# Experts' weights of a mixture layer: single 2 MB tiles from expert 12 on, in place of 4 MB pairs

### Which function is being tuned?

```python
D_MODEL, N_EXPERTS, TOP_K, D_FF = 1024, 32, 4, 1024
...
    logits = h.astype(jnp.float32) @ w_router.astype(jnp.float32) + b_router.astype(jnp.float32)
    top_val, top_idx = lax.top_k(logits, TOP_K)
    gates = jax.nn.softmax(top_val, axis=-1).astype(h.dtype)
...
        gu = xb @ w_gate_up[e] + b_gate_up[e]
        gl, up = jnp.split(gu, 2, axis=-1)
        gl = jnp.minimum(gl, SWIGLU_LIMIT)
        up = jnp.clip(up, -SWIGLU_LIMIT, SWIGLU_LIMIT)
        act = gl * jax.nn.sigmoid(SWIGLU_ALPHA * gl) * (up + 1.0)
        return act @ w_down[e] + b_down[e]
...
    return jnp.einsum('tkd,tk->td', y, gates)
```

### What does the change do?

The condition `singles` says which positions of the stream move alone. It begins to hold at position 72 (expert 12, part 0) in place of position 186 (expert 31, part 0). The loads, the counts on which they wait and the counts on which TensorE waits all follow from it; nothing else changes.

```diff
-        singles = lambda at: at < 2 * PARTS or at >= PARTS * (E - 1)
+        singles = lambda at: at < 2 * PARTS or at >= PARTS * (MID - 1)
```

### What did one profiled run look like?

The page is one execution under the profiler, slowest core; times in us unless marked ns, Lnnn a source line. Parts: engine busy times, 40 slices in busy tenths (PEclk is TensorE's granted clock), DMA queues, the critical chain, the costliest instruction groups (busy, mean ns, idle before and its releaser), DMA issues.

```text
span 1517.9 us, 17703 instructions
## 1 busy us (share of the span) xinstructions
PE 1396.4 (92%) x6783; PEld 763.1 (50%) x6783; DVE 610.1 (40%) x1604; ACT 298.3 (20%) x691; POOL 64.0 (4%) x68
## 2 busy tenths in 40 slices
PE   6999999999999979999899987989998898898896
PEld 3888888876777753343333332334333333233332
DVE  2566976968733453345233311212221221122124
ACT  2425311111340222111111110111111011111111
POOL 0000001204000110000000000000000000000000
PEclk8999999998999979999999998999999999999997
DMA  9634343132654939999999999999999999999990
GB/s 390 266 111 162 116 153 112 56 124 99 270 223 160 375 122 421 430 433 430 429 428 431 433 428 431 429 432 417 393 431 430 430 432 429 430 432 430 429 422 36
DMA packets 27762, 494.62 MB, mean 326 GB/s; under 512 B 5592, under 2 KB 6360, under 8 KB 9248
## 3 DMA queue, kind: packets, MB, share of 16 engines
q1 hardware_dynamic: 23376, 486.52, 76.3%
q0 software_dynamic: 2528, 4.33, 0.8%
q10 hardware_dynamic: 1776, 2.65, 0.5%
HBM read 489.88 MB, written 8.45 MB: 328 GB/s over the span
## 4 chain that ended last, share of the span: by engine, by line
PE 35%; DMA 26%; DVE 1%; issue 1%; ACT 0%; SPq 0%; DVEq 0%; ACTq 0%
PE ps L988 17%; DMA work<-experts_dram 10%; DMA ring<-experts_dram 10%; PE ps L996 9%; DMA spare<-experts_dram 6%; PE ps L973 3%; PE ps L1062 2%; PE ps L1002 1%; PE ps L1082 1%; PE ps L983 1%; PE ps L956 1%; PE ps L1134 1%; PE ps L967 0%; DVE yacc L1987 0%; DVE yacc L2191 0%
## 5 line engine op out<-in xcount | busy, mean ns | idle before, releaser
L988 PE MATMUL ps<-ring,XT 128*64 128x512 f32 x992 | 233.8, 621 | 37.5 <-DMA ring<-experts_dram 26.3
L2109 DVE TENSOR_TENSOR hT<-ps,btab 128x256 f32<-128x256 f32 (+1 forms) x64 | 27.7, 433 | 471.2 <-PE ps L1002 471.0
L577 PE MATMUL ps<-hT,ring 128*128 128x264 f32 x768 | 191.7, 398 | 1.8 <-DMA ring<-mix_dram 1.8
L988 PEld LDWEIGHTS ps<-ring,XT 128*64 128x64 f32 x992 | 72.8, 141 | 180.8 <-issue 148.0
L577 PEld LDWEIGHTS ps<-hT,ring 128*128 128x128 f32 x768 | 142.7, 193 | 24.2 <-DMA ring<-mix_dram 1.9
L988 PE MATMUL ps<-work,XT 128*64 128x512 f32 x512 | 116.1, 600 | 15.2 <-DMA work<-experts_dram 15.2
L1987 DVE TENSOR_TENSOR yacc<-yacc,ps 128x264 f32<-128x264 f32 x136 | 58.3, 429 | 165.2 <-PE ps L973 163.9
L988 PE MATMUL ps<-spare,XT 128*64 128x512 f32 x480 | 110.3, 608 | 12.1 <-DMA spare<-experts_dram 12.1
L996 PE MATMUL ps<-ring,AT 128*64 128x512 f32 x512 | 116.9, 598 | 0.5 <-DMA ring<-experts_dram 0.5
L1606 DVE SCALAR_TENSOR_TENSOR cvT<-uP,pv,cvT 128x256 f32<-128x256 f32 x240 | 104.0, 501 | 0.0
L973 PE MATMUL ps<-row,yw 128*128 128x264 f32 (+1 forms) x272 | 84.8, 427 | 6.7 <-DVE slot_gate L1979 3.1
(11 more groups left out here) (471 smaller groups left out, 1581.9 us busy)
## 6 DMA issues: line engine op xcount, KB each, us to landing
ring<-experts_dram SPq DMA_DIRECT2D x44, 4096.0 KB, 29.4
work<-experts_dram SPq DMA_DIRECT2D x22, 4096.0 KB, 29.2
spare<-experts_dram SPq DMA_DIRECT2D x21, 4096.0 KB, 29.9
ring<-mix_dram SPq DMA_DIRECT2D x32, 2048.0 KB, 7.9
ring<-experts_dram SPq DMA_DIRECT2D x8, 2048.0 KB, 9.1
spare<-experts_dram SPq DMA_DIRECT2D x6, 2048.0 KB, 15.7
work<-experts_dram SPq DMA_DIRECT2D x4, 2048.0 KB, 29.2
ring<-sdn_dram SPq DMA_DIRECT2D x2, 2048.0 KB, 7.8
```

The costliest lines, as they stand in the source:

```text
L577: mm = pe.matmul(ps[:, n % 2, 0:NT], ring[:, PLACE[j], k, (n % CPB) * P:(n % CPB + 1) * P], hT[:, k, :], start=(k == 0), stop=(k == KD - 1))
L988: mm = pe.matmul(ps[CAP * h:CAP * (h + 1), j, :], x, w[:, h * UW + (k % 4) * 512:h * UW + (k % 4 + 1) * 512], start=(k == 0), stop=(k == K ...
L2109: dve.tensor_tensor(glu, turned_in[0], bias(0), ALU.add).then_inc(chain, 1)
```

### How long did it take before?

| | us |
|---|---|
| median of 3 runs | 1517.56 |
| lowest, highest | 1515.43, 1518.59 |
| the profiled execution, its time | 1520.02 |
| the profiled execution, its span | 1517.9 |
| TensorE (PE) busy | 1396.4 (92%) |
| VectorE (DVE) busy | 610.1 (40%) |
| ScalarE (ACT) busy | 298.3 (20%) |
| transfers: total, mean rate | 494.62 MB, 326 GB/s |

### What happened to the run time?

Run time stayed within half a per cent, up by 0.33%.

The kernel after takes 1521.72 us (median of 9 runs, 1515.42 to 1524.5) beside 1517.56 us for the kernel before (9 runs on the same chip, 1514.95 to 1519.07). The medians differ by 4.2 us. The ratio is 1.0033, 95% interval 1.0017 to 1.0049, which is 5.0 us, between 2.6 and 7.4: slower, clear of the noise.

The account below looks back on a forecast made before the run. Weight transfers were taken to set the pace from about 600 us until the last weights arrive. From 1517.6 us, minus 4.0 for the dip, plus 0.5 for doubled issues, came 1514.1 us, range 1510.5 to 1519.0.

Parts of the forecast that it names:

- the dip: Weights' queue behind expert 16, nearly run dry: 257 GB/s in place of 430 from 1060 to 1070 us, a 4.0 us loss.
- the price of single tiles: Half-size tiles from expert 12 on: no price seen, as expert 31's singles ran at 426 GB/s, the weights' queue at 425.
- The 0.5 us for the doubled issues: Loads moved as single tiles: 0.5 us allowed, as an estimate, for issuing twice as many.
- its rival: Experts 12 to 30: singles 1% slower, 5.2 us, dip half closed, 1520.8 us; chance 0.10 of slower by over 0.2%.
- The gain at the dip: Behind expert 16: first single asked for at about 1055.8 us, before the queue runs dry, covering the dip; 4.0 us gained.
- All of the dip reaches the end: Behind expert 16 to the kernel's end: the full 4.0 us shortens the time, since TensorE waits for weights again.

### Why was the prediction wrong?

The prediction said 1514.1 us (1510.5 to 1519.0), faster by over 0.2% with a chance of one half; measured were 1521.72 us beside 1517.56, a ratio of 1.0033 (1.0017 to 1.0049), which is slower by 2.6 to 7.4 us.

**Main cause.** A pair (4 MB in one transfer) brings each partition one piece of 32 KB, a single tile (2 MB) one of 16 KB, and each piece costs the stage about 9 ns of a DMA engine's time beside its bytes. From 1100 to 1400 us the weights' queue moved 126.70 MB in place of 127.63, at a full DMA share, in a stage where TensorE waits for weights to the end. The 239 MB of experts 12 to 30 take 565.9 us at the 422.3 GB/s after and 561.8 us at the 425.4 before: 4.1 us, 0.22 for each expert. With pairs kept as they were but made of two 16 KB pieces, the queue moved 126.73 MB and the kernel took 1524.45 us, ratio 1.0052 (there 29 experts pay); with four 8 KB pieces 124.78 MB and 1532.93 us, ratio 1.0093. Neither the doubled number of transfers nor the order of reading in DRAM plays a part: twice the transfers at equal pieces gave 126.70 against 126.73 MB, and single tiles read as one run of 2 MB gave 126.67.

What arrives later can be counted in each profiled execution, from the first transfer of the experts' loads in order (at about 565 us) to the end of the last wait for weights (907.56 us in the kernel before):

| kernel | experts with 16 KB in place of 32 KB | by 0.22 us each | measured | time, by its ratio |
|---|---|---|---|---|
| after | 19 | 4.1, less the dip | 3.1 | 5.0 (2.6 to 7.4) |
| after, and pairs of two pieces before expert 12 | 29 | 6.3, less the dip | 5.5 | 5.3 (2.4 to 8.3) |
| pairs of two pieces throughout | 29 | 6.3 | 6.5 | 7.9 (5.0 to 10.8) |
| after, but pairs for experts 16 to 18 | 16 | 3.5, and a deeper dip | 6.1 | 3.5 (1.2 to 5.6) |

All in us more than the kernel before, each a single execution except the last column.

**The step that failed** is the price of single tiles, put at nothing ("I see no price there"). It set the 426 GB/s of a 20 us stretch, all traffic counted, against the 425 GB/s of the weights' queue alone over 300 us. The price to be found was 0.7%. Of the 8.5 MB that move in 20 us, 0.7% are 0.06 MB, four pieces of 16 KB, and as many fall in or out at the ends of such a stretch. No stretch of the profile before ran on 16 KB pieces alone for long, so the honest term was "unknown, up to 1%", or 5 us. The 0.5 us for the doubled issues, an estimate, is not borne out either: twice as many transfers at equal pieces moved the same. A real price was in the prediction as its rival (1% slower, 5.2 us, 1520.8 us), and it is the one that came, at 0.7%; the rows of the profile before gave no ground for holding a slower kernel to one chance in ten.

**The gain at the dip** was right in its mechanism and mis-sized. Expert 16 holds its parts long, so the queue ran dry behind it; with single tiles the first one behind it is asked for at 1051.42 us, before the queue runs dry, and 1060 to 1070 us run at 428 GB/s in place of 257. But the term of 4.0 us was the idle time averaged over 16 DMA engines, while a tile has arrived only when the slowest has brought its part. The share fell from 0.72 to 0.11 over the six microseconds before the new request, so by these shares the slowest was idle for about two at most (no run measures the engines one by one). With single tiles for experts 16 to 18 alone the time between two like waits on either side of the dip and the rest fell by 0.8 us, the time just behind it by 2.35, and the kernel took 1517.28 us, ratio 1.0006 (0.9988 to 1.0024). In the kernel after, from the wait that ends at about 997 us to the one at about 1177, it took 180.89 us in place of 180.96; six experts with singles at about 0.2 us each should have made that longer by 1.3, so the closed dip brought about 1.4; counted from the first transfer to the last wait it is 4.1 less 3.1, or 1.0.

**"All of the dip reaches the end"** held in the kernel after, for what there was. From about 997 us to the arrival of the same pair of expert 30 it took 449.22 us after (996.63 to 1445.85) and 447.37 before (996.46 to 1443.83): 1.9 us more, dip included. The last wait for weights ended at 1476.13 us in place of 1473.68. With single tiles for experts 16 to 18 alone it did not hold: the 0.8 us were gone by the last stretch, because the matmuls behind the wait at 1440.91 us came at a lower granted clock (0.83 from 1440 to 1450 us, eight of them in 3.44 us in place of 1.94) and TensorE did not wait for weights again. From there its own work set the time.

**What stays open.** The 3.1 us that the weights came later lie in the measured 2.6 to 7.4 us, near its lower end. What there may be beyond them is not shown. The candidate is the half clock of the last stretch, which costs 5.9 us when it comes (44.2 against 38.3 us from the last wait for weights to the end) and came in the profile before but not in the one after. Seven of the nine spans of the kernel after lie in an upper group, about 6 us above the other two, and their mean granted clock over the whole span is lower (0.965 to 0.969 against 0.972 and 0.974), as a half clock in so short a stretch would make it; with the same kernel reading each part as one run of 2 MB it was five of twelve. Against it, the last stretch ran at half clock in all five profiles of kernels with pairs up to expert 30 and at full clock in all three with single tiles from expert 12 on (one of them with pairs for experts 16 to 18). Whether single tiles make the half clock more frequent was not settled, and the spans of the kernel before do not fall into clean groups.

### What carries over to other kernels?

In a stage that is bound by transfers, first price the size of the contiguous piece that each partition gets: here halving it from 32 to 16 KB cost 0.7% of the whole stage (4.1 us over 19 experts), three to four times what closing a visible dip in the queue brought (1.0 to 1.4 us). Do not price a dip by the mean DMA share alone: here the mean said 4.0 us, and by the same shares the engine that finished last was idle for about two at most. If a stage needs finer release of slots in one place, split the transfers there and keep the large pieces elsewhere, and compare long stretches of the same queue before calling a price nil.

### What did the runs show of the hardware?

- A piece costs about 9 ns of a DMA engine's time at 8, 16 and 32 KB (1260, 1241 and 1232 ns for 32 KB), while twice as many transfers of equal pieces cost nothing that shows (126.70 against 126.73 MB in 300 us).
- Transfers to 64 partitions, issued in turn for the lower and the upper half, ran at 214 GB/s with a full DMA share, in place of 430 for all 128 partitions, and the kernel took 2088.15 us. The Trainium skill, "DMA: Bandwidth & Descriptors", section "The descriptor swizzle", says that partitions 0 to 63 are written through one half of the on-chip memory's ports (the even ones) and 64 to 127 through the other; half the ports at a time would give half the rate, which agrees with the number, but no run here isolates it.
- The granted clock of the last stretch differs between executions of kernels that do the same work there: 0.50 from 1495 to 1505 us in the profile before and in that with singles at experts 16 to 18, 1.00 in the profile after, each behind the same wait of 1.39 us. The stretch costs 5.9 us more at the lower level.
- With single tiles TensorE waits more often but for less each time, and the granted clock stayed higher: from 1143.80 to 1443.80 us it is 0.99 with waits of 0.3 to 2.4 us, where with pairs it is 0.97 with waits of up to 3.7 us, and behind several of the longer ones the first eight matmuls took 2.7 to 3.5 us in place of 1.94. While the transfers set the pace that gains nothing.
